# Second MLP: five of eight up chunks of a unit with seven block products in place of four

### Which function is being tuned?

```
h2 = rmsnorm(x, g_mlp[l])
u = relu(einsum('bsd,df->bsf', h2, w_up[l]))       # 2048 -> 8192
x = x + einsum('bsf,fd->bsd', u * u, w_down[l])    # 8192 -> 2048
```

### What does the change do?

Chunks 0, 2, 3, 4 and 6 now go with seven block products and chunks 1, 5 and 7 with eight (`SEVENS`). A unit has 26 slots in place of 24. `seven_products` and `eight_products` take the chunk's number. `combos` holds five sets of token sums and not four, so it grows from 16 KB to 20 KB for each partition and reaches 4 KB into `grow`; the sums are made elsewhere, four sets in `scr` (`sums_even`, chunks 0, 2, 4, 6, at slot 20) and one in `qk_moved` (`sums_odd`, chunk 3, at slot 22), and the split into high and low parts takes two instructions on each engine.

```diff
--- before.py
+++ after.py
@@ -131,8 +131,9 @@
 PLAIN_TURNS = {15: 0, 17: 1, 25: 2}
 
 SEVEN, EIGHT, DOWN = range(3)
-PAIRS = HALVES // 2
-FAST_UP = [(kind, part) for _ in range(PAIRS) for kind, parts in ((SEVEN, 4), (EIGHT, 2)) for part in range(parts)]
+SEVENS = (0, 2, 3, 4, 6)
+PAIRS = len(SEVENS)
+FAST_UP = [(SEVEN if j in SEVENS else EIGHT, part) for j in range(HALVES) for part in range(4 if j in SEVENS else 2)]
 FAST_DOWN = [(DOWN, part) for _ in range(2 * NC) for part in range(2)]
 UNIT, DOWN_SLOTS = len(FAST_UP), len(FAST_DOWN)
 STEP = UNIT + DOWN_SLOTS
@@ -294,6 +295,8 @@
         hidden_odd = scr[:, 2 * TT * CW:3 * TT * CW].rearrange("p (t n) -> p t n", t=TT)
         partial = scr[:, 3 * TT * CW:4 * TT * CW].rearrange("p (t n) -> p t n", t=TT)
 
+        sums_even = scr[:, 2 * TT * CW:4 * TT * CW].rearrange("p (n k s) -> p n k s", n=4, k=4)
+        sums_odd = qk_moved[:, CW:2 * CW].rearrange("p (n k s) -> p n k s", n=4, k=1)
         inner_sum = extra[:, TT * CW:TT * CW + CW].rearrange("p (b n) -> p b n", b=1)
 
         def raw_blocks(slot, kind, part):
@@ -640,9 +643,11 @@
 
             def seven_products(k, before):
 
-                first, last = k == 0, k == PAIRS - 1
-                sums = [(combos[:, 0, n, k, :], combos[:, 1, n, k, :]) for n in range(4)]
-                k1, k2 = 4 * k, 4 * k + 1
+                j = SEVENS[k]
+                first, last = j == 0, j == HALVES - 2
+                at = 4 if k == 2 else j // 2
+                sums = [(combos[:, 0, n, at, :], combos[:, 1, n, at, :]) for n in range(4)]
+                k1, k2 = 2 * j, 2 * j + 1
                 slot = weight_part(False)
                 before(0)
                 three(4, *token_tile(k1, 0), slot, 0, first, last)
@@ -658,17 +663,17 @@
                 slot = weight_part(True)
                 three(6, *sums[1], slot, 0, first, last).then_inc(half_used, 1)
 
-            def eight_products(k, before):
-
-                last = k == PAIRS - 1
+            def eight_products(j, before):
+
+                last = j == HALVES - 1
                 for n in range(2):
                     slot = weight_part(n == 1)
                     if n:
                         before(3)
                     for tt in range(TT):
                         for kk in range(2):
-                            ins = three(2 * n + tt, *token_tile(4 * k + 2 + kk, tt), slot, kk,
-                                        k == 0 and n == tt == 1 and kk == 0, last and kk == 1)
+                            ins = three(2 * n + tt, *token_tile(2 * j + kk, tt), slot, kk,
+                                        j == 1 and n == tt == 1 and kk == 0, last and kk == 1)
                     ins.then_inc(half_used, 1)
 
             def fast_up():
@@ -677,9 +682,11 @@
                     if n in (0, 2):
                         eng.wait_ge(summed, t.c["summed"] - (n == 0))
 
-                for k in range(PAIRS):
-                    seven_products(k, before if k == 0 else lambda n: None)
-                    eight_products(k, before if k == 0 else lambda n: None)
+                for j in range(HALVES):
+                    if j in SEVENS:
+                        seven_products(SEVENS.index(j), before if j == 0 else lambda n: None)
+                    else:
+                        eight_products(j, before if j == 1 else lambda n: None)
                 t.add("combined", 8)
 
             def fast_down(e, end=False):
@@ -1283,9 +1290,10 @@
                     t.add("raw")
 
             def split_combos():
-                eng.wait_ge(tokens_summed, 8)
-                eng.activation(combos[:, 0].rearrange("p n k s -> p (n k s)"), grow[:, :], ACT.Copy)\
-                   .then_inc(combos_high, 1)
+                eng.wait_ge(tokens_summed, 16)
+                for sums, ks in ((sums_even, slice(0, 4)), (sums_odd, slice(4, 5))):
+                    last = eng.activation(combos[:, 0, :, ks, :], sums, ACT.Copy)
+                last.then_inc(combos_high, 1)
 
             def copy_first(i):
 
@@ -1881,27 +1889,35 @@
                 eng.tensor_tensor(b[:, 2:3, :], b[:, 2:3, :], inner_sum, ALU.subtract).then_inc(sums_ready, 1)
                 t.add("sums", 3)
 
-            def sum_tokens():
+            def sum_tokens(sums, tiles, done):
 
                 eng.wait_ge(n_low, t.c["norm"])
-                tiles = h_both[:, :, :, :].rearrange("p (j r) e s -> p r e j s", r=4)
-                g = [grow[:, n * CW:(n + 1) * CW].rearrange("p (j s) -> p j s", s=P) for n in range(4)]
+                g = [sums[:, n] for n in range(4)]
                 for n, (r, tt) in enumerate(((1, 1), (0, 0), (0, 1), (1, 0))):
                     s = slice(tt * P, (tt + 1) * P)
                     eng.tensor_tensor(g[n], tiles[:, r, 0, :, s].bitcast(f32), tiles[:, r, 1, :, s].bitcast(f32),
                                       ALU.add).then_inc(tokens_summed, 1)
-                eng.wait_ge(tokens_summed, 3)
+                eng.wait_ge(tokens_summed, done + 3)
                 eng.tensor_tensor(g[0], g[2], g[0], ALU.add).then_inc(tokens_summed, 1)
                 eng.tensor_tensor(g[2], g[1], g[2], ALU.subtract).then_inc(tokens_summed, 1)
-                eng.wait_ge(tokens_summed, 5)
+                eng.wait_ge(tokens_summed, done + 5)
                 eng.tensor_tensor(g[1], g[0], g[1], ALU.subtract).then_inc(tokens_summed, 1)
-                eng.wait_ge(tokens_summed, 7)
+                eng.wait_ge(tokens_summed, done + 7)
                 eng.tensor_tensor(g[3], g[3], g[1], ALU.subtract).then_inc(tokens_summed, 1)
+
+            def sum_tokens_even():
+                sum_tokens(sums_even, h_both[:, :, :, :].rearrange("p (j r) e s -> p r e j s", r=4), 0)
+
+            def sum_tokens_odd():
+                tiles = h_both[:, 2 * SEVENS[2]:2 * SEVENS[2] + 2, :, :]
+                sum_tokens(sums_odd, tiles.rearrange("p (j r) e s -> p r e j s", r=2), 8)
 
             def low_combos():
                 eng.wait_ge(combos_high, 1)
-                parts = [combos[:, e].rearrange("p n k s -> p (n k s)") for e in range(2)]
-                eng.tensor_tensor(parts[1], grow[:, :], parts[0].bitcast(f32), ALU.subtract).then_inc(combos_low, 1)
+                for sums, ks in ((sums_even, slice(0, 4)), (sums_odd, slice(4, 5))):
+                    last = eng.tensor_tensor(combos[:, 1, :, ks, :], sums, combos[:, 0, :, ks, :].bitcast(f32),
+                                             ALU.subtract)
+                last.then_inc(combos_low, 1)
 
             def combine(step, i):
 
@@ -2004,7 +2020,9 @@
                     else:
                         low_part()
                     if y == COMBOS_AT - 4:
-                        sum_tokens()
+                        sum_tokens_even()
+                    if y == COMBOS_AT - 2:
+                        sum_tokens_odd()
                     if y == COMBOS_AT + 2:
                         low_combos()
                     if y in TAKES:
@@ -2344,7 +2362,7 @@
             invert()
             first_eighths(xs)
             with t.loop(eng, 1, QUARTERS - 1, low=SLOTS_ALL, raw=32, t=2 * NC, up=NC, done=SLOTS_ALL,
-                        summed=2 * NC, sums=6 * PAIRS, combined=16, copied=2, first=12 * HALVES // 2):
+                        summed=2 * NC, sums=6 * PAIRS, combined=16, copied=2, first=2 * (UNIT - PAIRS - (HALVES - PAIRS) + DOWN_SLOTS // 2)):
                 fast_body(xs, FAST_SLOTS)
             fast_body(xs, FAST_DOWN)
             last_down(xs, gain)
```

### What does the profiler show before the change?

The page is one execution under the profiler, slowest core; times in us unless marked ns, Lnnn a source line. Parts: engine busy times, 40 slices in busy tenths (PEclk is TensorE's granted clock), DMA queues, the critical chain, the costliest instruction groups (busy, mean ns, idle before and its releaser), DMA issues.

```text
span 2064.8 us, 23217 instructions
## 1 busy us (share of the span) xinstructions
PE 2008.3 (97%) x8825; PEld 1628.3 (79%) x8825; DVE 1437.5 (70%) x1507; ACT 1065.6 (52%) x1376; POOL 206.4 (10%) x407
## 2 busy tenths in 40 slices
PE   3999999999999999999999999999999999999998
PEld 1777568888888888888788888888888888888887
DVE  7989867656665555556646566756687887978875
ACT  3333535545444544544666755555555655656554
POOL 0000012001100200200001110000003113031130
PEclk9999999999999999999999999999999999999999
DMA  9999998878866656765555555456656657566573
GB/s 399 402 394 373 352 368 260 293 240 268 284 227 192 215 203 193 222 206 175 173 194 184 176 179 189 160 181 200 229 196 211 227 193 232 197 204 234 193 248 119
DMA packets 210425, 484.41 MB, mean 235 GB/s; under 512 B 17648, under 2 KB 26288, under 8 KB 201488
## 3 DMA queue, kind: packets, MB, share of 16 engines
q1 hardware_dynamic: 196048, 463.25, 65.6%
q0 software_dynamic: 13104, 16.27, 2.7%
q10 hardware_dynamic: 1168, 3.46, 0.4%
HBM read 459.84 MB, written 2.10 MB: 224 GB/s over the span
## 4 chain that ended last, share of the span: by engine, by line
PE 85%; DMA 6%; DVE 6%; ACT 2%; issue 1%; ACTq 0%; DVEq 0%
PE ps L604 23%; PE ps L606 23%; PE ps L605 23%; PE ps L635 4%; PE ps L636 4%; PE ps L634 4%; DVE scr L1672 3%; DMA raw<-in_w_mod 2%; DMA raw<-in_fnet_w 2%; DVE w_low L1659 2%; DMA raw<-in_w_mlp_in 2%; ACT w_high L1148 1%; DVE scr L1687 1%; PE ps L755 1%; PE ps L796 0%
## 5 line engine op out<-in xcount | busy, mean ns | idle before, releaser
L1659 DVE TENSOR_TENSOR w_low<-raw,w_high 128x1024 fp32r<-128x1024 f32 x464 | 563.7, 1222 | 419.9 <-ACT w_high L1148 419.6
L1148 ACT ACTIVATE w_high<-raw 128x1024 fp32r<-128x1024 f32 x464 | 486.7, 1058 | 584.2 <-PE ps L606 480.7
L604 PE MATMUL ps<-w_high,h_both 128*128 128x512 f32 x1152 | 457.4, 397 | 8.8 <-DVE w_low L1659 7.2
L605 PE MATMUL ps<-w_low,h_both 128*128 128x512 f32 x1152 | 450.6, 391 | 0.0
L606 PE MATMUL ps<-w_high,h_both 128*128 128x512 f32 x1152 | 450.5, 391 | 0.0
L604 PE MATMUL ps<-w_high,u_high 128*128 128x512 f32 x1152 | 449.6, 390 | 0.7 <-DVE u_low L2280 0.7
L606 PE MATMUL ps<-w_high,u_low 128*128 128x512 f32 x1152 | 448.6, 389 | 0.0
L605 PE MATMUL ps<-w_low,u_high 128*128 128x512 f32 x1152 | 448.5, 389 | 0.0
L1277 ACT ACTIVATE w_high<-raw 128x1024 fp32r<-128x1024 f32 x232 | 245.2, 1060 | 234.7 <-PE ps L606 117.6
L1862 DVE TENSOR_TENSOR w_low<-raw,w_high 128x1024 fp32r<-128x1024 f32 x232 | 283.1, 1221 | 95.7 <-ACT w_high L1277 91.2
L604 PEld LDWEIGHTS ps<-w_high,h_both 128*128 128x128 f32 x1152 | 217.6, 189 | 58.8 <-DVE w_low L1659 7.7
(11 more groups left out here) (227 smaller groups left out, 1563.9 us busy)
## 6 DMA issues: line engine op xcount, KB each, us to landing
raw<-in_w_mod SPq DMA_DIRECT2D x96, 1024.0 KB, 7.4
raw<-in_w_mlp_in SPq DMA_DIRECT2D x64, 1024.0 KB, 5.7
raw<-in_w_mlp_out SPq DMA_DIRECT2D x64, 1024.0 KB, 5.3
raw<-in_w_up SPq DMA_DIRECT2D x64, 1024.0 KB, 5.1
raw<-in_w_down SPq DMA_DIRECT2D x64, 1024.0 KB, 5.1
raw<-in_w_in SPq DMA_DIRECT2D x48, 1024.0 KB, 5.1
raw<-in_fnet_w SPq DMA_DIRECT2D x16, 1024.0 KB, 7.3
raw<-in_w_out SPq DMA_DIRECT2D x16, 1024.0 KB, 5.0
```

What stands on the lines that cost most here:

```text
L604: eng.matmul(dst, ah, wh, start=(k == first), stop=False)
L605: eng.matmul(dst, ah, wl, start=False, stop=False)
L1148: eng.activation(w_high[:, h % LEAD, :], raw[:, slot, (h % 2) * 2 * CW:(h % 2 + 1) * 2 * CW], ACT.Copy).then_inc(high_ready, 1)
L1659: eng.tensor_tensor(w_low[:, h % LEAD, :], raw[:, slot, piece], w_high[:, h % LEAD, :].bitcast(f32), ALU.subtract).then_inc(raw_used if h ...
```

### How fast was the old version?

| | |
|---|---|
| median of the timed runs | 2063.47 us |
| profiled execution, its own time | 2066.94 us |
| its span in the trace | 2064.80 us |
| mean granted clock of TensorE | 0.991 |
| TensorE busy | 2008.3 us, 97% |
| VectorE busy | 1437.5 us, 70% |
| ScalarE busy | 1065.6 us, 52% |
| matmuls of the six units, first and last start | 1507.9 and 1969.6 us |

### What did the forecast say?

TensorE was taken to bound the up units, VectorE 3.5 us behind. Pauses less saved matmuls, +18.9 us, and one clock fall, +1.7, gave +20.6 on 2063.47: 2084.1 us, range 2079.5 to 2091.

### Faster or slower?

The kernel now needs 0.93% more time.

The changed kernel takes 2085.55 us (median of four runs, 2083.96 to 2086.25) against 2064.11 us for the kernel before: 21.4 us between the medians. The ratio of the runs is 1.0093 with a 95% interval of 1.0080 to 1.0107, which is 16.5 to 22.1 us slower. The forecast was 2084.1 us, 20.6 us slower. The profiled execution took 2085.61 us, its span is 2083.8 us.

What follows compares the result with a forecast made beforehand.

Steps and rivals of the forecast that it cites:

- (1) The gain: TensorE in each up unit of the second MLP: 177 matmuls instead of 180, 0.68 us less, 4.1 us in six units.
- (2) The order: Up units: chunks 3 and 4, each directly behind a seven-product chunk, make TensorE pause 1.78 and 2.05 us; net +3.15 each unit.
- the walk: Slot-by-slot timing of three adjacent seven-product chunks through the four-slot ring: pauses of 1.78 and 2.05 us, nothing carried on.
- The added 0.12 for the restart: TensorE's first matmul after waiting for VectorE: the next starts 0.34 us later, not 0.23, so 0.12 us added per pause.
- (3) The token sums: First two eighths: eight more 128-column additions and a split in two instructions; 0 us taken, bounds 0 to 0.6 us once.
- (4) The moves: Combinations reaching into the g_final row, weight loads and the units' end order: claimed to cost nothing.
- (5) The clock: TensorE's clock may drop behind pauses in the up units: one fall that counts, +1.7 us, bounds 0 and 10.2 us.
- falls in most units: Rival: TensorE's clock falls in most up units, 5 to 10.2 us on top of the pauses, 2087 to 2092.6 us; chance 0.23.
- one pause only: Rival: one TensorE pause per up unit, because something lets chunk 4's weight sums start earlier: +6.6 us, 2070.1 us; chance 0.06.
- faster: Rival: the four-slot ring hides VectorE's extra work and TensorE keeps pace in the up units: -4.1 us, 2059.4 us; chance 0.04.
- more than forecast: Rival: each up unit pays a further pause of up to 1 us, up to +6 us, 2090 us; chance 0.08.
- the 0.6 us to spare behind c: First low of the eight-product chunk behind chunk 4: ready at 1630.10, wanted at 1630.71, so no pause there.

Runs made afterwards that it cites:

- the run of five S: Chunks 0, 2, 3, 4, 5 and 6 by seven block products, five of them in a row, chunk 5 using chunk 3's token sums: ratio 1.0197 to the kernel before.
- the cut sums: Changed kernel with weight sums over 8 columns, not 512: in chunks 3 and 4, ratio 1.0022 to the kernel before; in chunk 4 alone, 1.0048.
- the better order: Chunks 0, 1, 3, 4, 6 by seven, an eight-product chunk's first slot put inside where two sevens adjoin: ratio 1.0034 to the kernel before, units 41.95 us.

### Why was the prediction right, and where it missed?

- **(1) The gain.** 0.68 us a unit forecast, 0.68 measured (three sevens against four).
- **(2) The order.** Pauses of 1.78 and 2.05 us forecast, 1.77 and 2.02 measured; +3.15 us a unit forecast and 3.15 measured. It held because every term is a spacing of starts from the trace of before, and because the walk followed the release of each slot and not the sums of busy time. The added 0.12 for the restart is 0.11.
- **(3) The token sums.** Nothing forecast, and no wait of PE measured. The eight small additions took 1.74 us, where 2.4 were allowed.
- **(4) The moves.** g_final, the loads and the end of the unit show no cost: down stages are 43.52 us in every kernel, and from the last unit's end to the end of the span it is 94.5 us before and after. One cost was not on the list: see the loop's turn below, 0.74 us.
- **(5) The clock.** One fall that counts was taken, and there was one, behind unit 5's second pause. The timeline and the windows of the kernel after:

```profile
1873.99 0.50 PE L637 MATMUL ps<-w_high,combos 128*128 128x512 f32 x1 [1.56 <-DVE w_low L1870]
...
1880.85 0.50 PE L637 MATMUL ps<-w_high,combos 128*128 128x512 f32 x1 [1.79 <-DVE w_low L1870]
```

```profile
1882.00:1885.00 3.00, 3.00 (x9) 2.33 (x8) 2.75 (x4) 1.34 (x2) 0.00 (x0) 0.50 0.29 59
1885.00:1888.00 3.00, 3.00 (x14) 2.44 (x13) 1.61 (x3) 1.06 (x1) 0.00 (x0) 0.95 1.04 383
```

  The size is right, 1.6 to 1.7 us (the unit is 45.71 us). The reasoning had a flaw. It set its pauses of 1.78 and 2.05, which are delays of starts, beside 1.68 and 2.21, which are idle times of the profile. On the profile's scale its two pauses are 1.50 and 1.75, and the second stands just above the harmless 1.68, not halfway to 2.21. That favoured few falls more than the text knew. That one fall was taken and one came is partly luck. The three other executions of this kernel have a mean granted clock of 0.991 or 0.992 against 0.990 in the profiled one, and those of the run of five S, which had four falls, 0.990 or 0.991 against 0.986; so the number of falls may differ from one execution to the next.

The six units: 6 x 3.15 = 18.9 for the order and the products, 1.65 for the fall, 0.74 for the loop's turn, and about 0.1 each in units 5 and 6, whose pauses are a few hundredths longer: 21.5, with 21.6 measured. The forecast of 20.6 lacks the last two terms. Of the rivals, "falls in most units" did not come, with one unit in six, but it was near: the last section has falls behind waits of 1.76 to 1.79 us, which are this kernel's own; "one pause only" and "faster" failed on the sums' place in the chain, as the cut sums show; of "more than forecast" a part came true, by another way than the 0.6 us to spare behind c, where no wait appeared.

The Trainium skill's passage on short idles that swing the clock (TensorE: Matmul & The Clock Gate, "A second HAM failure mode: psum-queue depth-cycling") would have made the clock's term 10.2 us, its upper bound. The trace of the kernel after agrees with it for one pause in twelve; the run of five S agrees for four in twenty-four.

### What carries over to other kernels?

When work is moved from a bound engine to one with slack, don't divide the slack over the stage: walk the ring slot by slot where the new work stands densest, with the spacing of starts as PE's time and the distance from release to ready as the helper's. Alternating a costly chunk with a cheap one was worth more (1.8 us for each neighbouring pair) than a chunk's three matmuls saved (0.68 us). Count first whether the helper's total in the stage, lookahead included, still fits: here DVE's 41.9 us in the better order already stood above the 40.8 us to be beaten.

### What was not expected of the hardware?

**The loop's first turn.** In all kernels with five or six S and in none with three or four, DVE is late once, at the first turn of its loop. In the kernel after, the copy for E's first slot is ready at 1682.9, DVE's last low ends at 1682.5, and its next starts at 1684.30.

```profile
1681.86 0.68 DVE L1870 TENSOR_TENSOR w_low<-extra,w_high 128x512 fp32r<-128x512 f32 x1
1684.30 3.50 DVE L1870 TENSOR_TENSOR w_low<-raw,w_high 128x1024 fp32r<-128x1024 f32 x3 [1.76 <-ACT w_high L1284]
```

The profile puts the wait down to ACT, whose copy had been ready for 1.4 us. It makes PE wait 0.40 us (0.67 with both additions) at unit 3. The profile's queue for instruction loads, q14, has 41 or 42 entries in these kernels and 36 in the others. The two go together, and DVE's loop body is longer in these kernels, as each of its two units has at least one S more in place of an E; but no run changed the body's size alone, so the cause is open.

**The waits behind which the clock fell.** In the kernel after and in the run of five S, the later pauses of each unit show idle times of 1.70 to 1.79 us (two of 0.17 us, behind a fall, left out). None of the sixteen of up to 1.75 us was followed by a lower clock. Of the six of 1.76 to 1.79 us five were, each time for 3.4 us at half speed: 1.79 in unit 5 of the kernel after, and 1.76, 1.76, 1.78 and 1.79 in the run of five S. The sixth, 1.76 in unit 6 of the kernel after, was not. So falls came behind the longest waits, but these lengths differ by hundredths and all lie in units 5 and 6; that the length alone decides is not shown. The pauses of units 5 and 6 are longer in every kernel that has them, the first of each by some 0.06 us, and why that is stays open.
